# Retention's group norm: a head's two tiles are summed on VectorE before the product on TensorE

### Which function is being tuned?

```python
RET_HEADS, RET_DV = 8, 256

def head_group_norm(o):                       # o: (B, S, 8, 256), f32
    mu = jnp.mean(o, axis=-1, keepdims=True)
    var = jnp.mean(jnp.square(o - mu), axis=-1, keepdims=True)
    return (o - mu) * lax.rsqrt(var + EPS)

# in hybrid_layer, run twice
o_ret = head_group_norm(retention(rq, rk, rv)).reshape(B, S, RET_V_W)
y_ret = (o_ret * jax.nn.silu(rg)) @ w_ret_proj
```

### What does the change do?

TensorE's products with `part` read one tile per head instead of two: VectorE first adds the two tiles of each head of a group into `stg[:, 1, 2:4, :]` (`pair_sum`), for the mean from `w2` and for the variance from the squares. The sum of group 0 is made before rg begins, that of group g+1 at the end of group g's last step. The steps of a group move: the squares' sum is in the group's second block, the variance in its third (before: second), the reciprocal and the scaling in its fourth (before: third); ScalarE's sigmoid and square root change places.

```diff
--- before.py
+++ after.py
@@ -834,10 +834,10 @@
                         act.wait_ge(sem("gn_centred"), 4 * l + g + 1)
                         act.activation(stg_half(0), group(w2)(g), ACT.Square).then_inc(sem("gn_squared"), 1)
                     if j % 4 == 1:
+                        act.activation(group(w3)(g), group(w3)(g), ACT.Sigmoid).then_inc(sem("ga_gate"), 1)
+                    if j % 4 == 2:
                         act.wait_ge(sem("gn_eps"), 4 * l + g + 1)
                         act.activation(stg[:, 1, 0:2, :], stg[:, 1, 0:2, :], ACT.Sqrt).then_inc(sem("gn_root"), 1)
-                    if j % 4 == 2:
-                        act.activation(group(w3)(g), group(w3)(g), ACT.Sigmoid).then_inc(sem("ga_gate"), 1)
                     if j == 15:
                         act.wait_ge(sem("ga_gate"), 4 * l + 4)
                         act.dma_start(away["ga_gate"], w3[:, :, :]).then_inc(sem("ga_away"), 16)
@@ -1513,14 +1513,25 @@
                         mean = bank[0][:, :].rearrange("p (a b t) -> p a b t", a=2, b=1).to_broadcast([P, 2, 2, T])
                         tt(pair(group(w2)(g)), pair(group(w2)(g)), mean, ALU.subtract).then_inc(sem("gn_centred"), 1)
                     if j % 4 == 1:
+                        dve.wait_ge(sem("gn_squared"), n)
+                        pair_sum(stg_half(0)).then_inc(sem("gn_squares_paired"), 1)
+                    if j % 4 == 2:
                         dve.wait_ge(sem("gn_var"), n)
                         dve.tensor_scalar(vst, bank[1][:, :].rearrange("p (a t) -> p a t", a=2), EPS, None, ALU.add
                                           ).then_inc(sem("gn_eps"), 1)
-                    if j % 4 == 2:
+                    if j % 4 == 3:
                         dve.wait_ge(sem("gn_root"), n)
                         link(dve.reciprocal(vst, vst))
                         vb = vst.rearrange("p a (b t) -> p a b t", b=1).to_broadcast([P, 2, 2, T])
                         tt(pair(group(w2)(g)), pair(group(w2)(g)), vb, ALU.mult).then_inc(sem("gn_normed"), 1)
+                        if g < 3:
+                            pair_sum(group(w2)(g + 1)).then_inc(sem("gn_paired"), 1)
+
+                def pair_sum(src):
+                    two = pair(src)
+                    return tt(stg[:, 1, 2:4, :], two[:, :, 0, :], two[:, :, 1, :], ALU.add)
+                dve.wait_ge(sem("ret_stored"), RET_H * (l + 1))
+                pair_sum(group(w2)(0)).then_inc(sem("gn_paired"), 1)
                 project((l, "rg"), lambda j: tile(w1, j), side=norm_side)
                 dve.wait_ge(sem("gn_normed"), 4 * l + 4)
                 project((l, "cq"), lambda j: tile(cqr, j),
@@ -1969,17 +1980,15 @@
 
                     g = j // 4
                     if j % 4 == 0:
-                        pe.wait_ge(sem("ret_stored"), RET_H * (l + 1))
-                        src, b, done = group(w2)(g), bank[0], sem("gn_mean")
-                    elif j % 4 == 1:
-                        pe.wait_ge(sem("gn_squared"), 4 * l + g + 1)
-                        src, b, done = stg_half(0), bank[1], sem("gn_var")
+                        pe.wait_ge(sem("gn_paired"), 4 * l + g + 1)
+                        b, done = bank[0], sem("gn_mean")
+                    elif j % 4 == 2:
+                        pe.wait_ge(sem("gn_squares_paired"), 4 * l + g + 1)
+                        b, done = bank[1], sem("gn_var")
                     else:
                         return
                     for a in range(2):
-                        for e in range(2):
-                            mm = pe.matmul(b[:, a * T:(a + 1) * T], part[:, :], src[:, 2 * a + e, :],
-                                           start=(e == 0), stop=(e == 1))
+                        mm = pe.matmul(b[:, a * T:(a + 1) * T], part[:, :], stg[:, 1, 2 + a, :], start=True, stop=True)
                     mm.then_inc(done, 1)
                 project((l, "rg"), xs, side=norm_side)
                 project((l, "cq"), xs)
```

### What did one profiled run look like?

The page is one execution under the profiler, slowest core; times in us unless marked ns, Lnnn a source line. Parts: engine busy times, 40 slices in busy tenths (PEclk is TensorE's granted clock), DMA queues, the critical chain, the costliest instruction groups (busy, mean ns, idle before and its releaser), DMA issues. The chain is left out here.

```text
span 3308.5 us, 51560 instructions
## 1 busy us (share of the span) xinstructions
PE 3120.7 (94%) x20802; PEld 2695.4 (81%) x20802; DVE 2257.0 (68%) x2708; ACT 1487.9 (45%) x1868; POOL 108.0 (3%) x206
## 2 busy tenths in 40 slices
PE   6999997999999799999999999989999999999997
PEld 5898886888888688888877788868888888778886
DVE  7687877788665668657766677764855777665565
ACT  5454554335445333345444454443334544444443
POOL 0000000000000000000000000000000000000000
PEclk9999998999999899999999999989999999999998
DMA  5323774776444367646653477555744566335553
GB/s 213 129 103 131 259 264 166 283 252 226 150 166 178 147 223 257 233 152 219 255 182 134 167 274 275 212 184 191 273 164 161 191 249 216 140 140 218 190 178 115
DMA packets 103749, 650.04 MB, mean 196 GB/s; under 512 B 11649, under 2 KB 12801, under 8 KB 39809
## 3 DMA queue, kind: packets, MB, share of 16 engines
q1 hardware_dynamic: 71856, 512.44, 43.1%
q0 software_dynamic: 28528, 105.92, 8.8%
q10 hardware_dynamic: 3168, 28.84, 2.2%
HBM read 632.47 MB, written 14.68 MB: 196 GB/s over the span
## 5 line engine op out<-in xcount | busy, mean ns | idle before, releaser
L1662 PE MATMUL acc<-xs,whi 128*128 128x512 f32 x6960 | 2490.3, 402 | 75.3 <-DVE xs L1046 60.0
L1664 PE MATMUL acc<-xs,wlo 128*128 128x256 f32 x6960 | 1955.2, 281 | 0.0
L1662 PEld LDWEIGHTS acc<-xs,whi 128*128 128x128 f32 x6960 | 1316.3, 189 | 408.0 <-issue 52.6
L937 DVE TENSOR_TENSOR wlo<-raw,whi 128x2048 fp32r<-128x2048 f32 x459 | 1051.9, 2292 | 496.1 <-ACT whi L456 495.4
L1664 PEld LDWEIGHTS acc<-xs,wlo 128*128 128x128 f32 x6960 | 1322.3, 190 | 4.3 <-issue 3.3
L456 ACT ACTIVATE whi<-raw 128x2048 fp32r<-128x2048 f32 x459 | 874.8, 1906 | 0.0
L480 ACT ACTIVATE acctmp<-acc 128x256 f32<-128x256 f32 x547 | 208.9, 383 | 1287.2 <-PE acc L1664 1268.7
L991 DVE TENSOR_TENSOR w<-acc,acctmp 128x256 f32<-128x256 f32 (+1 forms) x464 | 199.3, 430 | 401.2 <-ACT acctmp L480 400.3
L959 DVE SCALAR_TENSOR_TENSOR modacc<-modw,cact,modacc 128x1024 f32<-128x1024 f32 x192 | 245.6, 1279 | 8.0 <-DMA modw<-in_modstream 6.6
L435 POOL DMA_DIRECT2D modw<-in_modstream x192 | 101.5, 529 | 2327.0 <-DVE modacc L974 1159.2
L545 ACT ACTIVATE smx<-smx,stat 128x128 f32<-128x128 f32 x96 | 43.0, 448 | 174.7 <-DVE stat L1124 174.7
(11 more groups left out here) (262 smaller groups left out, 2126.9 us busy)
## 6 DMA issues: line engine op xcount, KB each, us to landing
raw<-in_wstream SPq DMA_DIRECT2D x483, 1024.0 KB, 4.8
modw<-in_modstream POOLq DMA_DIRECT2D x192, 512.0 KB, 4.7
residual<-h ACTq DMA_DIRECT2D x2, 2048.0 KB, 6.4
ga_gate<-w ACTq DMA_DIRECT2D x2, 2048.0 KB, 10.8
gated_retention<-w ACTq DMA_DIRECT2D x2, 2048.0 KB, 8.9
h<-gated_retention ACTq DMA_DIRECT2D x2, 2048.0 KB, 9.1
h<-residual ACTq DMA_DIRECT2D x2, 2048.0 KB, 10.4
ga_w<-ga_gate ACTq DMA_DIRECT2D x8, 512.0 KB, 9.3
```

What stands on the lines that cost most here:

```text
L937: dve.tensor_tensor(out=wlo[s % SPL][:, :], in0=raw[s % RAW][:, :], in1=whi[s % SPL][:, :].bitcast(F32), op=ALU.subtract).then_inc(w_lo_do ...
L1662: pe.matmul(acc[par % 2][0:cols, :], whi[w][:, c:c + cols], x_split[:, k, :, :], start=(k == 0), stop=False, skip_group_check=True)
L1664: mm = pe.matmul(acc[par % 2][0:cols, 0:T], wlo[w][:, c:c + cols], x_split[:, k, 0, :], start=False, stop=(k == kts - 1), skip_group_check ...
```

### How fast was the old version?

| what | before |
|---|---|
| time, median of 3 runs | 3310.68 us |
| profiled execution: time, span | 3310.22 us, 3308.5 us |
| granted TensorE clock, mean | 0.979 |
| TensorE busy (products) | 3120.7 us, 94% |
| TensorE weight loads | 2695.4 us, 81% |
| VectorE busy | 2257.0 us, 68% |
| ScalarE busy | 1487.9 us, 45% |
| GpSimd busy | 108.0 us, 3% |
| HBM traffic | 196 GB/s over the span |

### Did it help?

Run time went up by 0.73%.

With the change the kernel takes 3336.86 us, the median of 5 runs (3331.97 to 3341.99), against 3315.15 us for the kernel before in the same comparison (5 runs, 3305.86 to 3316.75). The ratio is 1.0073, with a 95% interval of 1.0052 to 1.0093: slower by 24 us, 17 to 31. The profiled execution had a span of 3339.5 us and a mean granted clock of 0.973 (before: 0.979). The five timed runs with the change had mean clocks of 0.973 to 0.976, 29 runs of the kernel before 0.977 to 0.983, so the lower clock is not a matter of the profiled execution alone.

A forecast was written before the change was run, and what follows sets the result against it. The prediction took TensorE to bound the kernel in the rg stage and summed 3310.7 - 12.3 (products removed) + 25.8 (new wait) + 3 (last group, first squares' sum) + 3 (lower clock) = 3330 us, range 3318 to 3345.

The forecast's parts named there:

- Where the kernel is bound: In the rg stage TensorE bounds the kernel, 5.54 us a weight block; nothing gives a wait back, as blocks follow one another.
- The products removed: On TensorE in rg, each mean and variance falls from four products to two: 0.77 us less, 16 times, 12.3 us.
- The new wait: TensorE wants the next group's sum at 5.54 us, VectorE has it at 9.84: 4.3 us, three groups a layer, 25.8 us.
- The lower clock: After a TensorE stall the granted clock falls to 0.50, costing 3 us; one stall in six does this, 3 us more.
- The end of the last group and the first squares' sum: Last group's scaling runs into the cq blocks, and the first squares' sum is tight: 3 us for both, a guess.

### Why was the prediction right, and which of its terms was mis-sized?

The main cause: the change puts the sum of the next group's tiles behind the reciprocal (3.35 us) and the scaling (1.22 us) at the end of a group's VectorE steps, and TensorE, which bounds this stage, asks for it one block later. TensorE waited for it six times, 25.7 us in all by the starts of its products, and after each wait it ran at the lower clock (1.2 of 2.4 GHz) for some microseconds, 14.7 us more. With this sum alone moved into the block before, the loss was gone (3305.8 us against 3311.7 before). With the sum left in its block but put ahead of the reciprocal, these waits were gone as well (3313.6 us against 3311.7 before).

- *Where the kernel is bound.* It was forecast that TensorE bounds the stage and that nothing gives a wait back. Right. What the change moves on TensorE lies between a layer's first mean and the third block of the cq projection; by the starts of products this stretch took 219.15 us in both layers before and 246.41 us with the change. With the six waits filled by products that nobody reads, 4.32 to 4.35 us each and 26.0 us together, it was 26.05 us longer than in a kernel in which TensorE waits for neither sum: none of it came back.
- *The products removed, 12.3 us, half of 1.54 us sixteen times.* Right: two products instead of four took 0.68 us, so a little more than half went. With both sums made earlier on VectorE, so that TensorE waits for neither, the stretch was 13.1 us shorter than before, and the time 11 us lower (ratio 0.9968, 0.9956 to 0.9981).
- *The new wait, 4.3 us six times, 25.8 us.* Right: six waits of 4.07 to 4.18 us by the view of waits, and 25.7 us together by the starts of products. The sum was ready 9.8 us after its block's end, as forecast. The sum of two tiles, estimated at 0.69 us from rows of other lengths, took 0.68 us.
- *The lower clock, 3 us: one stall in six, 3 us each.* This is the term that was mis-sized. The price of one was about right, 2.4 to 2.5 us, but all six stalls had it. The starts behind the first wait show the price: the mean's two products took 1.51 us instead of 0.68 us, the next pair of weight products 1.00 instead of 0.54, and four more pairs 0.59 to 0.64 instead of 0.35 each, together 2.4 us. Over both layers it is the stretch with the change less that without waits for the sums, 40.4 us, less the waits, 25.7 us: 14.7 us, 2.45 us a stall. With the waits filled, the granted clock stayed at 1.00 and the stretch was 14.4 us shorter than with the change. The price was drawn from a window of the kernel before at clock 0.50, behind one in which TensorE was busy for 2.02 us of 6; for the share of one in six there was no row at all. The Trainium skill's page "TensorE: Matmul & The Clock Gate", section "HAM oscillation — how this bites in real kernels", describes a loop whose wait in every turn makes TensorE begin every turn at the lower clock; the trace agrees, with a clock of 0.77 and 0.67 in the two windows of 6 us around the first wait.
- *The end of the last group and the first squares' sum, 3 us, a guess.* Almost nothing of it showed. TensorE waited 0.69 us in each layer's cq blocks, against 0.56 us before, and never for the first squares' sum. With the steps moved alone the time was that of before (ratio 1.0001, 0.9990 to 1.0011).

The sum by the traces is -13.1 + 25.7 + 14.7 = 27.3 us, where the forecast had -12.3 + 25.8 + 3 + 3 = 19.5; the timed difference is 24 us, 17 to 31. The clock term was 11.7 us too small, and the small terms that did not come, with a little from the other two, took 3.9 us of that back, which is luck. The time, 3336.86 us against a forecast of 3330, stayed in the range (3318 to 3345) because its upper end was drawn for stalls that mostly lower the clock, which is what happened. The forecast also started from 3310.7 us, while the kernel before took 3315.15 us beside the changed one.

What the forecast did not see is a second tight place, which the first one hides. The squares' sum stands behind a weight split in a group's second block. Once the next group's sum was early, TensorE waited for the squares' sum instead, 7.6 us in six waits of 1.2 to 1.4 us, and only 4 of the 13 us came out. Both sums had to be moved before the removed products showed.

### What carries over to other kernels?

Work that is taken from the bounding engine and given to another becomes a producer in front of it: ask at which point of that engine's program order the result is ready, and at which the bounding engine asks for it, counted from the same block's end. Put a small result that the bounding engine waits for ahead of long steps that nobody waits for yet. And when a first late result is moved, count the next one again with the wait gone, since the blocks then come sooner and a result that was just in time no longer is.

### What was not expected of the hardware?

TensorE's granted clock fell to the lower level in each of six waits of 4.07 to 4.18 us in which it did nothing, and in none of six waits of 1.2 to 1.4 us for the other sum; it stayed at 1.00 where the same time was filled with products. After the long waits it ran for 5.0 to 5.7 us before the pairs of products were back at 0.35 us. A wait of 4.1 us thus cost 6.7 us here: 4.3 us from start to start of the products around it, and 2.4 us of slower products behind it.
